# Six norms of a two-block transformer: the next layer's first weight unit in plain fp32 on tiles without the root

## The chip, the cores and the metric

One core of a Trainium2 chip runs the whole program in one launch. The metric is the device time of one execution in microseconds, the median of several runs.

## What is computed

The reference runs two blocks over x (256 tokens by 1024 features, fp32). Every sublayer begins with the same modulated norm, which is the place of the change:

```python
def rms_norm(x, g):
    y = xf * lax.rsqrt(jnp.mean(xf * xf, axis=-1, keepdims=True) + EPS)
    return y * g
def modulate(x, g, shift, scale):
    return rms_norm(x, g) * (1 + scale) + shift
def half_ffn(x, g, shift, scale, gate, w13, w2):
    return x + 0.5 * gate * swiglu(modulate(x, g, shift, scale), w13, w2)
```

The first block has, for each of two layers, a half feed-forward layer, a mixer (attention with a pooling branch in layer 0, a gated MLP over tokens, `mixer_c`, in layer 1) and another half feed-forward layer. The second block has a mixer (retention and chunk attention, `mixer_e`; stick-breaking attention, `mixer_o`) and a mixture of 16 experts, twice. The scales, shifts and gates come from c through two large modulation matrices, whose rows are summed beside the feed-forward layers.

## The kernel before

x and h lie features first: eight tiles (d = 0 to 7) of 128 features by 256 tokens. Weights arrive from HBM by a ring of four slots, in *units* of 1 MB (128 x 2048 fp32: eight k tiles by 256 output features). A feed-forward layer has 22 units, 11 up and 11 down (an up unit gives one 128-wide tile of each half of the SwiGLU).

**Split products.** For most layers the kernel multiplies in a rounded fp32 format (fp32r) in three parts: high weights by high h, high weights by low h, low weights by high h. ScalarE makes the high half of a unit (`split`, `split_in`, a copy into `FFN_HIGH`, `IN_HIGH`, `E_HIGH` or `O_HIGH`), VectorE the low half in the ring itself (`ring_low`, a subtraction). A unit is then 48 products of 128x256. Some units are multiplied as plain fp32, without a split: unit 0 of each output projection (`out_proj`, source `CAT,ring`).

**The norm between two layers.** The old layer's products end in PSUM; VectorE adds them into X, tile by tile (`x_updated`). ScalarE squares each tile (`sq_ready`), VectorE adds some of the squares (`ffn_sq_added` behind a feed-forward layer, `sq_added` behind an output projection), TensorE takes the mean over features with `mean1024` (`mean_square`, L934) and then runs eight products with the identity (`keep_busy`, L942). ScalarE makes the root by Ln and Exp (L1784, L1786; `rt_ready`). For each d VectorE makes H = X x NA x root (L2412), ScalarE adds the shift and rounds to `H_HIGH` (L1811), VectorE makes `H_LOW` (L2407; `h_low`), one tile behind. TensorE runs unit 0 k by k as tiles come (`lead_products`, L1103, or the first unit in `ffn`, L1043), then the other units in order.

**What sets the order.** Each engine runs its own list as written. On ScalarE unit n+2 is split while unit n runs; the splits of units 0 and 1 of the next layer stand in the last two units of the old one, and that of unit 2 stands behind the norm's eight tiles and a table load. VectorE's list has the low halves in the same places, and, beside feed-forward layers, the adds of modulation rows (`add_chunk`, L2465; their number per unit is the table `CHUNKS_AT`). SyncE issues a unit's load when the unit four before it is done. GpSimd does nothing but a few DMAs and memsets (L2303 to L2321).

The norms are numbered 0 to 9. Norm 2 stands behind the first output projection (ahead of the second feed-forward layer, `ffn(1)`), 3 between the second and third feed-forward layers, 4 ahead of `c_in`, 5 behind the projection `c_out`, 6 ahead of `e_in`, 8 behind the first mixture of experts, ahead of `o_in`. In `mixer_e` and `mixer_o` TensorE alternates half units with small steps of the attention (`half_unit`); the mean squares of the first query unit (L1384) stand behind the first half of unit 1.

Of the kernel before, what the change touches and what calls it, by code (L numbers as in the profile page):

```python
# [97 lines left out]
for _m in range(FT // 2 - 2):  # L98
# [260 lines left out]
def program(nc, x_in, cols_in, tabs_in, pool_w_in, w_sp_in, b_sp_in, router_in, router_b_in, rel_in,  # L359
            mod_w, mod_dual, mod_rows, up_w, down_w, lin_w, moe_w, ext_dram, out):  # L360
    with ExitStack() as ctx:
# [110 lines left out]
        hr_ready = sem("hr_ready")  # L472
        ld_cond, scales_ready = sem("ld_cond"), sem("scales_ready")
# [207 lines left out]
        O_HIGH = (IN_HIGH[1], rounded("O_HIGH", late_at, [P, UW])[:, :], IN_HIGH[0])  # L681
# [20 lines left out]
        def _(sp):  # L702
# [61 lines left out]
            def moe(l):  # L764
# [4 lines left out]
                for p, (q, i, w) in enumerate(MOE_ORDER):  # L769
# [9 lines left out]
                    if p == MOE_SLOTS - 1:  # L779
                        sp.wait_ge(xn_ready, KT * (8 + 2 * l))  # L780
# [70 lines left out]
        def _(pe):  # L851
# [91 lines left out]

            def spread_roots():
# [84 lines left out]
            def ffn(f):  # L1029

                norm_n, first = FFNS[f][0], UNIT0[f"ffn{f}"]
                for n, (kind, i) in enumerate(FFN_UNITS):
                    pe.wait_ge(w_low, SPLIT0[f"ffn{f}"] + n + 1)
                    high, low = ffn_high(f, n), ring_low[:, (first + n) % SLOTS, 0:UW]
                    if kind == "up":

                        pe.wait_ge(g_ready, FT * f + i - 1)
# [7 lines left out]
                        if i == 0:  # L1045
# [79 lines left out]
            def by_features(name, n, unit, tile, after):  # L1125
# [3 lines left out]
                def body(g, s, i):  # L1129
                    in_arrived(name, unit, g, s, i)  # L1130
                    wait(pe, lin_ready, i + (t0 - 3))
                    lead = isinstance(i, int) and i == 0 and unit == 0
                    if lead:
                        last = lead_products(name, after)
                    for c in range(0 if lead else 2):
# [18 lines left out]
            def out_proj(name, n):  # L1154
# [18 lines left out]

                pe.wait_ge(sq_added, (KT - 3) * (OUT_NORMS.index(n) + 1))
# [147 lines left out]
            def half_unit(name, units, after, i, c):  # L1322

                bank = 6 + i % 2
                if c == 0:
# [3 lines left out]
                if i == 0:  # L1329
                    last = lead_products(name, after, bank) if c == 0 else None  # L1330
# [3 lines left out]
                if last is not None and (c or i == 0):  # L1334
                    last.then_inc(unit_done, 1)
# [406 lines left out]
            for d in range(KT - 1):  # L1742
                mean_square(8, d)
            mean_square(8, KT - 1)
            keep_busy(8, 8)
# [5 lines left out]
        def _(act):  # L1751
# [13 lines left out]
            def norm(n):  # L1765
                N, base, shift, _, _, before = NORMS[n]
                load_table(EXP_LN if n else SQRT)
                if n == 8:
                    split_in("o_in", 0)
                for d in range(KT):  # L1770
# [6 lines left out]
                    if d in (3, 5) and n in (2, 5):  # L1777
                        split(FIRST_UNIT[n], d // 4)
# [13 lines left out]
                if n == 0:  # L1792
                    act.wait_ge(ext_stored, 16)
                for d in range(KT):
# [7 lines left out]
                    act.wait_ge(xn_ready, KT * n + d + 1)  # L1802
# [34 lines left out]
            def split_in(name, i):  # L1837
# [5 lines left out]
                act.wait_ge(unit_done, u - 3 if early else max(UNIT0[name], u - 1))  # L1843
# [39 lines left out]
            def ffn(f):  # L1883
# [5 lines left out]
                for n, (kind, i) in enumerate(FFN_UNITS):  # L1889
# [6 lines left out]
                    if kind == "up":  # L1896
# [104 lines left out]
            def mixer_c():  # L2001
                for t in range(4):
# [116 lines left out]
            def mixer_o():  # L2119

                def evacuate_o(i):

                    kind, c = O_UNITS[i]
                    act.wait_ge(unit_done, UNIT0["o_in"] + i + 1)
# [36 lines left out]
                split_o(1)  # L2161
# [140 lines left out]
        def _(pool):  # L2302
# [7 lines left out]
            pool.dma_start(ext_dram, ext).then_inc(ext_stored, 16)  # L2310
            pool.wait_ge(ext_stored, 16)
# [5 lines left out]

            pool.wait_ge(acc_steps, steps_after(N_GROUPS * GROUP_CHUNKS - 1))
            pool.dma_start(BIAS, bass.AP(ext_dram.tensor, 0, [[1, P], [512, 8], [1, S]])).then_inc(ld_ext, 16)
            pool.wait_ge(ld_ext, 16)  # L2320
            pool.memset(BIAS[CH:P, :, 3 * CH:S], -BIG).then_inc(bias_masked, 1)  # L2321


        @block.vector
        def _(dve):
# [16 lines left out]
            def norm_columns(n, part=slice(0, KT)):  # L2342
# [3 lines left out]
                for j in range(N // S):  # L2346
# [796 lines left out]
```

## Time and profile before

| | us |
|---|---|
| median of 3 runs | 2084.68 (2082.21 to 2088.2) |
| the profiled execution | 2079.22 |
| its span | 2077.3 |
| TensorE busy | 2022.6 (97%) |
| VectorE busy | 1109.8 (53%) |
| ScalarE busy | 706.6 (34%) |
| GpSimd busy | 6.7 (0%) |

Times in the rows further down are microseconds from the start of the span. A row of a timeline gives the start, the length, engine and line, the instruction with its output and inputs, a count where several follow each other, and in brackets how long the engine stood idle before it and what it waited for. TensorE's instructions overlap: a product's record is longer than the distance to the next. The products with the identity count as busy time. PEclk is the granted share of TensorE's clock: 1.00 is 2.4 GHz, 0.50 is 1.2 GHz.

### The profile page before, as it was taken

What the parts mean: (1) busy time and instruction counts of PE and PEld (TensorE: products, weight loads), DVE (VectorE), ACT (ScalarE), POOL (GpSimd) and SP (SyncE); (2) the same over time, 40 slices, a digit from 0 to 9 for tenths busy, and PEclk for the clock granted to TensorE, in tenths of its full rate; (3) what the DMA queues carried; (4) which work ended last, traced back from release to release, by engine and by line L of the source; (5) the groups of instructions that cost most, each with busy time, mean ns of one, the idle gap of its engine ahead of it and who ended that gap; (6) DMA issues with size and microseconds to landing.
All of it is one profiled execution on the core that took longest, in us unless ns stands there. A gap on an engine that the chain in (4) does not pass through costs nothing.

```text
span 2077.3 us, 30309 instructions
## 1 busy us (share of the span) xinstructions
PE 2022.6 (97%) x12686; PEld 1628.0 (78%) x12686; DVE 1109.8 (53%) x1460; ACT 706.6 (34%) x969; POOL 6.7 (0%) x16
## 2 busy tenths in 40 slices
PE   9999999998999999999899989999999999999998
PEld 7888888876999999999899988884445488844453
DVE  4896768425777776873687755451111254521111
ACT  4222232235543453444544455431111255411111
POOL 0000000000000000000000000000000000000000
PEclk9999999999999999999999999999999999999999
DMA  8676868540688768874488843369999732799997
GB/s 332 216 237 230 294 212 295 189 190 21 235 304 296 280 241 290 305 263 158 159 289 305 304 161 143 115 255 369 371 372 360 306 122 102 264 357 371 365 363 264
DMA packets 169726, 535.21 MB, mean 258 GB/s; under 512 B 12256, under 2 KB 81192, under 8 KB 143344
## 3 DMA queue, kind: packets, MB, share of 16 engines
q1 hardware_dynamic: 167904, 524.34, 69.6%
q0 software_dynamic: 944, 5.72, 0.7%
q10 hardware_dynamic: 736, 3.14, 0.4%
q8 instruction: 105, 1.72, 0.3%
q14 instruction: 37, 0.30, 0.0%
HBM read 532.08 MB, written 1.06 MB: 257 GB/s over the span
## 4 chain that ended last, share of the span: by engine, by line
PE 88%; DVE 6%; ACT 4%; issue 1%; DMA 1%; DVEq 0%; SPq 0%; ACTq 0%
PE PS L1043 17%; PE PS L1609 13%; PE PS L965 12%; PE PS L1115 7%; PE PS L1065 7%; PE PS L1628 7%; PE PS L1004 5%; PE PS L1170 5%; PE PS L1552 2%; PE PS L1576 2%; PE PS L862 1%; DVE ring_low L2426 1%; PE PS L934 1%; PE PS L912 1%; PE PS L1103 1%
## 5 line engine op out<-in xcount | busy, mean ns | idle before, releaser
L1043 PE MATMUL PS<-h_parts,FFN_HIGH 128*128 128x256 f32 x2112 | 383.1, 284 | 2.9 <-DVE h_parts L2407 2.9
L1043 PEld LDWEIGHTS PS<-h_parts,FFN_HIGH 128*128 128x128 f32 x2112 | 329.0, 192 | 3.7 <-issue 3.4
L1043 PE MATMUL PS<-h_parts,ring_low 128*128 128x256 f32 x1056 | 298.7, 283 | 0.0
L2434 DVE TENSOR_TENSOR ring_low<-ring,FFN_HIGH 128x2048 fp32r<-128x2048 f32 x99 | 226.8, 2291 | 42.6 <-ACT FFN_HIGH L1856 42.3
L2465 DVE SCALAR_TENSOR_TENSOR roots<-CB,cond_rows,roots 128x1024 f32<-128x1024 f32 x186 | 238.3, 1281 | 9.0
L1856 ACT ACTIVATE FFN_HIGH<-ring 128x2048 fp32r<-128x2048 f32 x99 | 189.0, 1909 | 105.3 <-DMA ring<-down_w 92.7
L1043 PEld LDWEIGHTS PS<-h_parts,ring_low 128*128 128x128 f32 x1056 | 202.6, 192 | 0.0
L1065 PE MATMUL PS<-GATED_HIGH,FFN_HIGH 128*128 128x256 f32 x528 | 149.4, 283 | 0.0
L1065 PE MATMUL PS<-GATED_LOW,FFN_HIGH 128*128 128x256 f32 x528 | 149.4, 283 | 0.0
L1065 PE MATMUL PS<-GATED_HIGH,ring_low 128*128 128x256 f32 x528 | 149.4, 283 | 0.0
L965 PE MATMUL PS<-h_parts,W_HIGH 128*128 128x512 f32 x352 | 138.9, 395 | 0.0
L965 PE MATMUL PS<-H_LOW,W_HIGH 128*128 128x512 f32 x352 | 137.7, 391 | 0.0
L965 PE MATMUL PS<-h_parts,ring_low 128*128 128x512 f32 x352 | 137.6, 391 | 0.0
L2986 DVE SCALAR_TENSOR_TENSOR SG<-SG,small,PS 128x256 f32<-128x256 f32 x40 | 19.2, 481 | 205.3 <-ACT SG L2216 205.3
L1609 PE MATMUL PS<-moe_ring,HX 128*64 128x512 f32 (+1 forms) x448 | 127.0, 594 | 0.0
L1609 PE MATMUL PS<-G,HX 128*64 128x512 f32 (+1 forms) x416 | 127.0, 595 | 0.0
L1609 PEld LDWEIGHTS PS<-moe_ring,HX 128*64 128x64 f32 (+1 forms) x448 | 44.7, 148 | 78.9 <-issue 78.7
L1609 PEld LDWEIGHTS PS<-G,HX 128*64 128x64 f32 (+1 forms) x416 | 44.5, 149 | 78.8 <-issue 78.7
L2978 DVE TENSOR_TENSOR YGL<-PS,YGH 128x512 fp32r<-128x512 f32 x40 | 26.0, 686 | 143.0 <-ACT YGH L2209 143.0
L1065 PEld LDWEIGHTS PS<-GATED_HIGH,FFN_HIGH 128*128 128x128 f32 x528 | 101.4, 192 | 0.0
L1065 PEld LDWEIGHTS PS<-GATED_LOW,FFN_HIGH 128*128 128x128 f32 x528 | 101.4, 192 | 0.0
L1065 PEld LDWEIGHTS PS<-GATED_HIGH,ring_low 128*128 128x128 f32 x528 | 101.4, 192 | 0.0
(380 smaller groups left out, 3873.7 us busy)
## 6 DMA issues: line engine op xcount, KB each, us to landing
CB<-mod_rows SPq DMA_DIRECT2D x192, 512.0 KB, 5.9
ring<-up_w SPq DMA_DIRECT2D x88, 1024.0 KB, 4.9
G<-moe_w SPq DMA_DIRECT2D x80, 1024.0 KB, 11.0
moe_ring<-moe_w SPq DMA_DIRECT2D x80, 1024.0 KB, 11.6
ring<-lin_w SPq DMA_DIRECT2D x55, 1024.0 KB, 4.8
ring<-down_w SPq DMA_DIRECT2D x43, 1024.0 KB, 5.8
X<-moe_w SPq DMA_DIRECT2D x32, 512.0 KB, 10.1
H<-moe_w SPq DMA_DIRECT2D x32, 512.0 KB, 10.7
```

The source lines that it names most:

```text
L965: return mm(PS[:, 2 * (i % 2) + h, :], a[:, k, h * P:(h + 1) * P], b[:, k, :], start=(k + j == 0), stop=(k == KT - 1 and j == 2), skip_gro ...
L1004: last = mm(PS[:, DOWN0_BANK[4 * half + d], :], a[:, t, d, :], b, start=(v % 6 + t + i == 0), stop=(final and t == len(tiles) - 1 and i == 2),
L1043: return mm(PS[:, i % 2, h * S:(h + 1) * S], a[:, k, h * P:(h + 1) * P], b[:, k, :], start=start, stop=(k == KT - 1 and j == 2), skip_grou ...
L1065: last = mm(PS[:, bank, half * S:(half + 1) * S], a[:, t, d, :], b[:, at, :], start=(j + p + half == 0), stop=(j == FT - 1 and p == 2), sk ...
L1115: last = mm(dst, a, b, start=(k + j == 0), stop=(k + j == KT + len(pairs) - 2))
L1170: last = mm(PS[:, i, c * S:(c + 1) * S], w[:, k, c * P:(c + 1) * P], x[:, k, :], start=(k + j == 0), stop=(k + j == KT + len(pairs) - 2))
L1552: last = mm(PS[:, n % 2, cut], h, LIST[k % 2][:, t, 0:wide], start=(t + m == 0), stop=(t + m == TT), skip_group_check=True)
L1609: last = mm(PS[c, 2 + g, :].rearrange("p (f n) -> p f n", f=2), HX[k % 2][:, d, m * CAP + c.start:m * CAP + c.stop], w.rearrange("p (f k) ...
L1628: last = mm(PS[c, n, :].rearrange("p (a n) -> p a n", a=2), GX[:, 2 * h + f, c], w[:, cut, :], start=(h + f == 0), stop=(h + f == 2), skip ...
L1856: af(ffn_high(f, n)[:, 0:width], ring[:, u % SLOTS, 0:width], ACT.Copy).then_inc(w_high, 1)
L2434: tt(ring_low[:, u % SLOTS, 0:width], ring[:, u % SLOTS, 0:width], ffn_high(f, n)[:, 0:width], ALU.subtract)\
L2465: stt(out=acc, in0=w, scalar=c, in1=acc, op0=ALU.mult, op1=ALU.add).then_inc(acc_steps, 1)
```

## The change

For norms 2, 3, 4, 5, 6 and 8 (`LEADS`) unit 0 of the layer behind the norm is no longer split. GpSimd, which had no such work, makes tiles X x NA *without the root* (`raw`, one `tensor_scalar` a tile) as X is updated, with the shift in a 257th column. TensorE multiplies them by the unit in the ring as plain fp32 (`lead`: 16 products of 128x257), with the mean squares placed between two of its k's (after three, four or six of eight) and no products with the identity. Root and shift are applied behind the product: VectorE multiplies both PSUM tiles by the root (`RAW`) and copies the two shift columns (`RAW_SHIFT`); ScalarE's evacuation adds the shift as its bias.

The units from 1 on are multiplied as before. Of their eight tiles of h VectorE now makes the even ones, and GpSimd the odd ones, raw tile times root (`xn_odd`); unit 1 is the one that runs k by k. Behind a feed-forward layer VectorE adds six squares instead of four, behind all updates (`squares_summed`). The splits of unit 0 are gone from ScalarE and VectorE, the one of `o_in`'s unit 1 stands where that of unit 0 stood, and `CHUNKS_AT` moves the row sums of a layer's first two units to the next two.

```diff
-    ([1] * 4 + [2, 1, 1] * 5 + [0, 2, 2] + [2, 1, 1] * 3 + [0, 0], []),
+    ([0, 0, 2, 2] + [2, 1, 1] * 5 + [0, 2, 2] + [2, 1, 1] * 3 + [0, 0], []),
...
+LEADS = {2: "ffn1", 3: "ffn2", 4: "c_in", 5: "ffn3", 6: "e_in", 8: "o_in"}
+LEAD_BANK = {n: 0 if n == 8 else 4 for n in LEADS}
...
+            def lead(n):
+                name, before = LEADS[n], NORMS[n][5]
+                u, made = UNIT0[name], (KT + 2) * LEAD_AT[n]
+                arrived(u)
+                if n in AFTER_DOWN:
+                    pe.wait_ge(x_updated, UPDATES[before] - KT + 4)
+                w = slot(u)
+                means_at = 2 if n in OUT_NORMS else 5 if n == 8 else 3
+                for k in range(KT):
+                    pe.wait_ge(raw_tiles, made + 2 + k + 1)
+                    for c in range(2):
+                        last = mm(PS[:, LEAD_BANK[n] + c, 0:S + 1], w[:, k, c * P:(c + 1) * P], raw_tile(n, k), start=(k == 0),
+                                  stop=(k == KT - 1), skip_group_check=True)
+                    if k == means_at:
...
+                        mean_square(n, 0)
+                        mean_square(n, KT - 2)
+                        mean_square(n, KT - 1)
+                last.then_inc(unit_done, 1)
...
                     last.then_inc(unit_done, 1)
                     sums(f, n)
-                pe.wait_ge(ffn_sq_added, 3 * f)
-                mean_square(AFTER_DOWN[f], 0)
-                for d in range(4, KT):
-                    mean_square(AFTER_DOWN[f], d)
-                keep_busy(AFTER_DOWN[f], 8)
+                lead(AFTER_DOWN[f])
...
-                act.wait_ge(unit_done, u - 3 if early else max(UNIT0[name], u - 1))
+                act.wait_ge(unit_done, u - 3 if early else UNIT0[name] if i <= 2 else u - 1)
...
-                    if kind == "up":
+                    if n == 0:
+                        act.wait_ge(raw_taken, 2 * LEAD_AT[FFNS[f][0]] + 2)
+                        af(SG[:, 0, 0:S], RAW[:, 0, :], ACT.Silu, bias=RAW_SHIFT[:, 0:1]).then_inc(silu_ready, 1)
+                    elif kind == "up":
...
+            def raw(n):
+                base, shift, before = NORMS[n][1], NORMS[n][2], NORMS[n][5]
+                at = base + shift * KT
+                pool.wait_ge(scales_ready, 4 + LEAD_AT[n] + 1)
+                for d in range(KT):
+                    pool.wait_ge(x_updated, UPDATES[before] - (KT - 1 - d))
+                    if d == 0:
+                        most, final = raw_shifts(n)
+                        pool.tensor_copy(most, M[:, at:at + KT - 1, 0:1]).then_inc(raw_tiles, 1)
+                        pool.tensor_copy(final, M[:, at + KT - 1, 0:1]).then_inc(raw_tiles, 1)
+                    pool.tensor_scalar(raw_tile(n, d)[:, 0:S], X[:, d, 0:S], NA[:, n, 0, d:d + 1], None, ALU.mult)\
+                        .then_inc(raw_tiles, 1)
+                pool.wait_ge(rt_ready, n + 1)
+                pool.wait_ge(raw_tiles, (KT + 2) * (LEAD_AT[n] + 1))
+                for d in range(1, KT, 2):
+                    pool.tensor_tensor(H[:, d, 0:S], raw_tile(n, d)[:, 0:S], NORM_R[:, 0:S], ALU.mult).then_inc(xn_odd, 1)
...
-                    for j in range(N // S):
+                    for j in range(0 if n in LEADS and d % 2 else N // S):
...
+                if n in LEADS:
+                    dve.wait_ge(unit_done, UNIT0[LEADS[n]] + 1)
+                    banks = slice(LEAD_BANK[n], LEAD_BANK[n] + 2)
+                    ts(RAW_SHIFT, PS[:, banks, S], 0.125 if n == 8 else 1.0, None, ALU.mult).then_inc(raw_taken, 1)
+                    tt(RAW, PS[:, banks, 0:S], NORM_R[:, 0:S].unsqueeze(1).to_broadcast([P, 2, S]), ALU.mult)\
+                        .then_inc(raw_taken, 1)
```

The lists of two engines at norm 3 show where things now stand. ScalarE before, from the split of the third feed-forward layer's unit 1 (`FFN_HIGH_56`) to that of unit 2 (`FFN_HIGH_57`); `CAT` holds the squares, `G` the root, `h_parts` the high tiles:

```order
L1856 ACTIVATE FFN_HIGH_56<-ring 128x2048
L1757 ACT_TABLE_LOAD
L1774 ACTIVATE CAT<-X 128x256 x8
L1784 ACTIVATE G<-PS,eps 128x256
L1786 ACTIVATE G<-G 128x256
L1811 ACTIVATE h_parts<-H,M 128x256 x8
L1757 ACT_TABLE_LOAD
L1856 ACTIVATE FFN_HIGH_57<-ring 128x2048
L1898 ACTIVATE SG<-PS 128x256
```

The same stretch of ScalarE now:

```order
L1917 ACTIVATE FFN_HIGH_56<-ring 128x2048
L1813 ACT_TABLE_LOAD
L1830 ACTIVATE CAT<-X 128x256 x8
L1840 ACTIVATE G<-PS,eps 128x256
L1842 ACTIVATE G<-G 128x256
L1872 ACTIVATE h_parts<-H,M 128x256 x8
L1813 ACT_TABLE_LOAD
L1917 ACTIVATE FFN_HIGH_57<-ring 128x2048
L1961 ACTIVATE SG<-SG,small 128x256
```

Nothing moved there: the split of unit 2 keeps its place behind the eight tiles and the table load; the SiLU behind it reads `RAW` instead of PSUM. VectorE before, from the low half of unit 1 to that of unit 2:

```order
L2434 TENSOR_TENSOR ring_low<-ring,FFN_HIGH_56 128x2048
L2542 SCALAR_TENSOR_TENSOR X<-PS,HG,X 128x256 x6
L2528 TENSOR_TENSOR CAT<-CAT 128x256 x3
L2542 SCALAR_TENSOR_TENSOR X<-PS,HG,X 128x256 x2
L2348 SCALAR_TENSOR_TENSOR NA<-M,cols 128x8
L2412 SCALAR_TENSOR_TENSOR H<-X,NA,G 128x256 x2
L2407 SCALAR_TENSOR_TENSOR h_parts<-H,M,h_parts 128x256
...
L2407 SCALAR_TENSOR_TENSOR h_parts<-H,M,h_parts 128x256 x2
L2434 TENSOR_TENSOR ring_low<-ring,FFN_HIGH_57 128x2048
```

VectorE now:

```order
L2552 TENSOR_TENSOR ring_low<-ring,FFN_HIGH_56 128x2048
L2456 SCALAR_TENSOR_TENSOR NA<-M,cols 128x8
L2669 SCALAR_TENSOR_TENSOR X<-PS,HG,X 128x256 x8
L2655 TENSOR_TENSOR CAT<-CAT 128x256 x5
L2523 SCALAR_TENSOR_TENSOR H<-X,NA,G 128x256
L2518 SCALAR_TENSOR_TENSOR h_parts<-H,M,h_parts 128x256
...
L2518 SCALAR_TENSOR_TENSOR h_parts<-H,M,h_parts 128x256 x3
L2535 TENSOR_SCALAR small<-PS 128x2
L2536 TENSOR_TENSOR SG<-PS,G 128x2x256
L2552 TENSOR_TENSOR ring_low<-ring,FFN_HIGH_57 128x2048
```

The columns NA moved ahead of the updates, the adds of squares behind all eight of them and from three to five; every second tile of h is gone, and the evacuation of the raw unit stands ahead of unit 2's low half.

## Rows read from the trace of the kernel before

**Rows 1.** The page: busy us, share of the span, instructions.

```profile
PE 2022.6 (97%) x12686; PEld 1628.0 (78%) x12686; DVE 1109.8 (53%) x1460; ACT 706.6 (34%) x969; POOL 6.7 (0%) x16
```

**Rows 2.** Timeline of TensorE, 732.6 to 740.2: start, length, what, [idle before].

```profile
734.82 2.43 PE L934 MATMUL PS<-CAT,tabs 128*128 128x256 f32 x10 [1.78 <-DVE CAT L2528]
...
740.00 0.47 PE L1043 MATMUL PS<-h_parts,FFN_HIGH 128*128 128x256 f32 x2 [0.97 <-DVE h_parts L2407]
```

**Rows 3.** Timeline of ScalarE, 726 to 758.

```profile
737.79 0.42 ACT L1786 ACTIVATE G<-G 128x256 f32<-128x256 f32 x1
...
744.25 0.51 ACT L1811 ACTIVATE h_parts<-H,M 128x256 fp32r<-128x256 f32 x1 [0.28 <-DVE H L2412]
...
746.07 1.92 ACT L1856 ACTIVATE FFN_HIGH<-ring 128x2048 fp32r<-128x2048 f32 x1
...
752.15 0.39 ACT L1898 ACTIVATE SG<-PS 128x256 f32<-128x256 f32 x1 [1.06 <-PE PS L1043]
...
757.91 0.39 ACT L1898 ACTIVATE SG<-PS 128x256 f32<-128x256 f32 x1 [2.76 <-PE PS L1043]
```

**Rows 4.** Timeline of VectorE, 728.3 to 751.

```profile
730.59 2.44 DVE L2542 SCALAR_TENSOR_TENSOR X<-PS,HG,X 128x256 f32<-128x256 f32 x6
732.94 0.94 DVE L2528 TENSOR_TENSOR CAT<-CAT 128x256 f32<-128x256 f32 x2
...
748.02 2.29 DVE L2434 TENSOR_TENSOR ring_low<-ring,FFN_HIGH 128x2048 fp32r<-128x2048 f32 x1 [2.74 <-ACT FFN_HIGH L1856]
```

**Rows 5.** Groups by line: count | busy us, mean ns | idle before.

```profile
L1170 PE MATMUL PS<-CAT,ring 128*128 128x256 f32 x128 | 28.7, 382 | 5.5 <-DVE CAT L2691 3.1 <-DVE CAT L2774 1.5 <-ACT CAT L1976 0.5
...
L2321 POOL MEMSET CB<- 64x512 f32 x1 | 0.5, 520 | 6.9 <-DMA CB<-ext_dram 6.9
```

**Rows 6.** Timelines of TensorE and ScalarE behind the first output projection.

```profile
535.50 0.59 PE L934 MATMUL PS<-G,tabs 128*128 128x256 f32 x2
...
538.36 0.42 ACT L1786 ACTIVATE G<-G 128x256 f32<-128x256 f32 x1
...
552.74 0.39 ACT L1898 ACTIVATE SG<-PS 128x256 f32<-128x256 f32 x1 [1.07 <-PE PS L1043]
```

**Rows 7.** Timelines of VectorE, TensorE and ScalarE ahead of e_in.

```profile
1222.24 2.44 DVE L2542 SCALAR_TENSOR_TENSOR X<-PS,HG,X 128x256 f32<-128x256 f32 x6
...
1226.12 3.87 PE L934 MATMUL PS<-CAT,tabs 128*128 128x256 f32 x10 [3.01 <-DVE CAT L2528]
...
1247.05 0.40 PE L1115 MATMUL PS<-h_parts,E_HIGH 128*128 128x256 f32 x2
...
1237.53 2.57 ACT L1757 ACT_TABLE_LOAD   x2
```

**Rows 8.** Timelines of TensorE, ScalarE and VectorE ahead of o_in.

```profile
1654.26 3.72 PE L934 MATMUL PS<-SG,tabs 128*128 128x256 f32 x16 [1.59 <-ACT SG L1774]
...
1658.53 0.42 ACT L1786 ACTIVATE G<-G 128x256 f32<-128x256 f32 x1
...
1677.10 0.60 ACT L2130 ACTIVATE G<-PS 128x512 f32<-128x512 f32 x1 [5.72 <-PE PS L1115]
...
1667.33 2.29 DVE L2426 TENSOR_TENSOR ring_low<-ring,O_HIGH 128x2048 fp32r<-128x2048 f32 x1 [1.31 <-ACT O_HIGH L2138]
```

**Rows 9.** Waits of TensorE by line: us in total, times, longest.

```profile
PE PS L1315 <- DVE G L2687: 4.4, 1, 4.4
PE PS L1170 <- DVE CAT L2691: 3.1, 1, 3.1
...
PE PS L1115 <- DVE ring_low L2426: 2.6, 1, 2.6
```

**Rows 10.** Windows: length, busy us (count) of PE, PEld, DVE, ACT, POOL, PEclk, DMA.

```profile
990.51:993.51 3.00, 3.00 (x14) 3.00 (x15) 1.62 (x5) 0.63 (x1) 0.00 (x0) 0.50 0.00 0
998.88:1002.30 3.42, 3.42 (x16) 3.03 (x17) 3.42 (x2) 3.42 (x2) 0.00 (x0) 1.00 0.00 0
1669.67:1672.67 3.00, 3.00 (x14) 3.00 (x15) 3.00 (x2) 1.71 (x1) 0.00 (x0) 0.50 0.50 208
```

More of the change, by code:

```diff
@@ L243 @@
     H_TILE0.append(H_TILE0[-1] + (0 if _n in H_SPLIT0 else KT * _norm[0] // S))
+XN0 = [0]
+for _n in range(len(NORMS)):
+    XN0.append(XN0[-1] + (KT // 2 if _n in LEADS else KT))
 AFTER_DOWN = (1, 3, 4, 6)
@@ L1129, in body @@
                 def body(g, s, i):
+                    known = isinstance(i, int) and unit == 0
+                    if known and i == 0 and after in LEADS:
+                        return
                     in_arrived(name, unit, g, s, i)
                     wait(pe, lin_ready, i + (t0 - 3))
[L1132 to L1135, printed above, removed]
+                    first = known and i == int(after in LEADS)
+                    if first:
+                        last = first_products(name, after, i, i)
+                    for c in range(0 if first else 2):
                         last = in_products(name, unit + i, s, PS[:, (tile + s) % 4, c * S:(c + 1) * S], False,
@@ L1333, in half_unit @@
                                        slice(c * P, (c + 1) * P))
-                if last is not None and (c or i == 0):
+                if last is not None and (c or i == 1):
                     last.then_inc(unit_done, 1)
@@ L1741, in _ @@
             moe(0)
[L1742 to L1745, printed above, removed]
+            lead(8)
             mixer_o()
@@ L1911, in evacuate @@
             def evacuate(name, tile, unit, dst, func=ACT.Copy, scale=1.0, reverse=False):
-                if name in SPLIT0 and unit + 1 < dict(UNITS)[name] and (unit or name == "o_in"):
+                if name in SPLIT0 and 2 <= unit < dict(UNITS)[name] - 1:
                     split_in(name, unit + 1)
@@ L2001, in mixer_c @@
             def mixer_c():
-                for t in range(4):
+                split_in("c_in", 2)
+                act.wait_ge(raw_taken, 2 * LEAD_AT[4] + 2)
+                for c in range(2):
+                    last = af(C_U[:, c, :], RAW[:, c, :], ACT.Gelu_apprx_tanh, bias=RAW_SHIFT[:, c:c + 1])
+                last.then_inc(lin_ready, 1)
+                for t in range(1, 4):
                     evacuate("c_in", t, t, C_U[:, 2 * t:2 * t + 2, :], func=ACT.Gelu_apprx_tanh)
@@ L2123, in evacuate_o @@
                     kind, c = O_UNITS[i]
+                    if i == 0:
+                        act.wait_ge(raw_taken, 2 * LEAD_AT[8] + 2)
+                        for c in range(2):
+                            last = af(O_QK[:, c, :], RAW[:, c, :], ACT.Identity, scale=0.125, bias=RAW_SHIFT[:, c:c + 1])
+                        last.then_inc(lin_ready, 1)
+                        return
                     act.wait_ge(unit_done, UNIT0["o_in"] + i + 1)
@@ L2414, in norm @@
                                    op0=ALU.mult, op1=ALU.mult)
-                    last.then_inc(xn_ready, 1)
+                    if n not in LEADS or d % 2 == 0:
+                        last.then_inc(xn_ready, 1)
                     if d and n in H_SPLIT0:
```

148 lines of the change are left out of this document (104 added, 44 removed).

## The prediction

> **What bounds the kernel now.** First the page: TensorE is busy for 97% of the span [rows 1], so time is won only where it stands still or does work that nobody needs. Then the timeline of one of the six norms, the one between the second feed-forward layer and the third, engine by engine [rows 2 to 4]. TensorE's last product is over 1.78 us ahead of 734.82, at 733.04 (the next could have been issued at 732.9). It then waits for the sum of squares, runs the mean squares from 734.82, spends time on products with the identity, and starts unit 0 of the next layer at 740.00 [rows 2]. Unit 1 is over where the SiLU that waits for it starts, at 752.15 [rows 3]. So from 732.9 to 752.0, 19.1 us, TensorE does two units; one unit takes 5.76 us (757.91 less 752.15 [rows 3]). The reader should see a second thing in these rows: what stands behind the root. The root is ready at 737.79 + 0.42 = 738.21. ScalarE makes the eighth high tile of h until 744.76, loads a table, and only then splits the weights of unit 2, from 746.07 to 747.99 [rows 3]; VectorE's low half of them follows until 750.31 [rows 4]. Unit 2 is thus ready 12.1 us behind the root, 1.7 us before TensorE asks for it. That slack decides what the change is worth.
>
> **The change, part by part.** (1) Unit 0 as a plain fp32 product. In the trace 128 records of plain fp32, 128x256, take 28.7 us [rows 5]: 0.224 us each, two records to a product, so 16 products take 16 x 2 x 0.224 = 7.2 us, against 5.76 for a split unit. Three mean-square products stand within (6 x 0.224 = 1.34 us). From its start L0, TensorE is through unit 0 and unit 1 at L0 + 7.2 + 1.34 + 5.76 = L0 + 14.3, if nothing starves it. For the norm above that is 732.9 + 14.3 = 747.2, 4.8 us earlier than before. The identity products cost nothing before and give nothing now, since TensorE was waiting beside them.
>
> (2) The root. Behind a feed-forward layer the five adds of squares now come behind all eight updates of X: 730.59 + 8 x 0.40 = 733.85 (six updates in 2.44), then five adds at 0.49 (two in 0.94), so 736.3 [rows 4]. TensorE reaches the mean squares after four of eight k's, at 732.9 + 4 x 0.9 = 736.5. Before, the root is there 738.21 - 734.82 = 3.4 us behind the first of ten records [rows 2, 3]; with four records fewer (0.9 us) it comes 2.5 us behind, at 739.0, 0.8 us later than 738.21. Behind an output projection the means come after three k's: 535.5 + 2.7 + 2.5 = 540.7 against 538.36 + 0.42 = 538.8 [rows 6], 1.9 us later.
>
> (3) The tiles of h. VectorE makes four tiles instead of eight, GpSimd the odd four. Before, the eighth high tile is ready 744.76 - 738.21 = 6.55 us behind the root [rows 3]. With four fewer instructions and the same one-ahead order (a product, the high tile, the low tile, each at about 0.4) I count 5.85 us, 0.7 less, if a GpSimd tile takes under 1.3 us and does not hold up VectorE. The trace has no such instruction. The nearest row is a memset, 512 columns in 0.52 us [rows 5]: 256 columns in one pass are 0.26 us, in three passes (two inputs, one output) 0.78. That lies under 1.3, and under the 0.9 us in which TensorE takes a raw tile. For the raw tiles, the shift columns and the semaphores of GpSimd I therefore charge nothing; what hides them is TensorE's own pace.
>
> (4) What is late next. Unit 2's weights are still split behind the root, the eight tiles and the table load. The diff takes the wait on earlier units off this split but leaves its place. So unit 2 is ready 12.1 - 0.7 = 11.4 us behind the root. In the norm above: 739.0 + 11.4 = 750.4, while TensorE is free at 747.2. It waits 3.2 us and starts unit 2 at 750.4 instead of 752.0: **1.6 us won**, not 4.8. The c_in norm has the same layout and an evacuation less ahead of that split; I take 1.5. Behind the first output projection: 540.7 + 11.4 = 552.1 against 552.6 (the SiLU at 552.74 [rows 6]): 0.5, with TensorE waiting 2.3 us; norm 5, behind the other projection, the same 0.5.
>
> (5) The norm ahead of e_in. Before, TensorE idles 3.01 us up to 1226.12 and then needs 3.87 us for ten mean-square records that take 2.43 elsewhere [rows 2, 7]: its clock was down. Now the first four updates free the banks at 1222.24 + 1.7 = 1223.95, unit 0 starts there, the sums end at 1227.95, the root comes 2.5 later, at 1230.4. Behind it stand the tiles (5.85), two table loads (2.57 [rows 7]) and unit 2's split (1.9 and, on VectorE, 2.4), so unit 2 can start at 1243.2; the raw unit's evacuation, square and mean square fit in beside that last step. Before, it starts at 1247.05 [rows 7]. Won: 3.8. TensorE, through unit 1 at 1227.95 + 1.34 + 3.6 + 5.76 = 1238.7, waits for the square until about 1242.3, 3.6 us.
>
> (6) The norm ahead of o_in. Before, the root is there at 1658.95, unit 1's split ends 10.7 us later at 1669.62, and unit 1, 5.76 of work, is over only at 1677.10 [rows 8], again at a low clock [rows 10]. Now unit 1 is split ahead of the norm. The old products end at 1654.26 - 1.59 = 1652.67 [rows 8]; with means after six k's (5.4) the root comes at 1652.6 + 5.4 + 2.5 = 1660.5. Unit 1 starts 740.00 - 738.21 = 1.8 behind the root, as unit 0 did [rows 2], and ends at 1668.0. Unit 2 takes the place that unit 1 had: ready at 1660.5 + 10.7 - 0.7 = 1670.5. Before, it starts at 1677.0. Won: 6.5, with a wait of 2.5.
>
> (7) Chunks of the row sums move from the first two units of a layer to the next two. VectorE sits out 2.74 us ahead of unit 2's split [rows 4], and ffn3's first units carried two chunks each before, so two chunks fit beside a unit. Nothing.
>
> Sum: 1.6 + 1.5 + 0.5 + 0.5 + 3.8 + 6.5 = **14.4 us won**.
>
> (8) The clock takes part of it. Four idle stretches of TensorE in the stages that run dense exceed 2.5 us: 4.4, 3.1 and 2.6 [rows 9] and 3.0 [rows 7]. Behind three of them the clock was low: granted at 0.50, the level of 1.2 GHz, behind those of 4.4 and 2.6 [rows 10], and seen in the 3.87 us behind that of 3.0; behind that of 3.1 it stays at 1.00 [rows 10]. Such a stretch costs some 1.5 us (3.87 less 2.43 [rows 2, 7]; 7.4 less 5.76 [rows 8] is 1.6). The change makes six waits of 2.3 to 3.6 us ahead of unit 2, where it removes two of these. I let four of six fall: 6.0 us. Net: 14.4 - 6.0 = 8.4 us.
>
> **The rivals.** *GpSimd and VectorE take turns (slower or no change).* Place: the eight tiles behind the root and the adds of squares. If no GpSimd instruction runs beside a VectorE instruction that reads two SBUF tensors, the twelve VectorE instructions at 0.4 and four GpSimd tiles at about 0.65 alternate. I count the eighth high tile 7.3 us behind the root instead of 5.85: 1.45 on all six norms, 8.7; the adds lose some 0.6 in three, 1.8. The win falls to 14.4 - 10.5 = 3.9, all six waits grow to 3.7 and more, and with five low clocks (7.5) it ends 3.6 us **slower**. It decides from 1.15 us of delay a norm (8.4 less one more low clock of 1.5, shared among six). For it: 12 x 0.4 is 4.8 us of the 5.85, so there is little room beside. Against it: no row shows the two side by side, since GpSimd is hardly used. The Trainium skill's page "SBUF — State Buffer", section "Who interferes with whom", states this rule: a VectorE instruction with two SBUF inputs and a GpSimd instruction that reads SBUF exclude each other for a whole instruction. By that rule this rival would be the forecast; no run here shows it yet.
>
> *The waits ahead of unit 2 leave the clock up.* For: the stretch of 3.1 us did, and five of the six new ones are no longer than some 3.2. Then all 14.4 us stay won.
>
> *GpSimd is too slow.* Place: the raw tiles that unit 0 eats, and the odd tiles of h. At 2 us a tile the fourth raw tile delays the means by 2 to 4 us in four norms and the eighth tile of h comes 2.5 us late in six: 4 x 3 + 6 x 2.5 = 27 worse, 18 slower than before. It decides from about 1.5 us a tile, nearly six times the memset's 0.26.
>
> **How the numbers follow.** The profiled execution took 2079.2 us (span 2077.3); the median of the runs is 2084.7, 5.5 above it. Forecast: 2079.2 - 8.4 = 2070.8, on the median's scale 2084.7 - 8.4 = **2076.3**, say 2076 (chance 0.45). Turns: 2084.7 + 3.6 = 2088 (0.32). Clock stays up: 2084.7 - 14.4 = 2070 (0.11). Slow GpSimd: about 2103, less where the tile is nearer to 1.5 us (0.12). The range leaves out the last and the edges: 2068 to 2091. A measurement of this kernel tells 0.3%, 6.3 us, from no change. Faster by more: three quarters of the forecast's chance and the 0.11, 0.44. Within: the rest of the forecast and two thirds of the turns, 0.34. Slower: the rest of the turns and the slow GpSimd, 0.22.
>
> **What would show it.** In the changed profile: TensorE's timeline of a norm without an idle stretch between the old layer and unit 0, 32 plain records of about 0.224 us, and one idle stretch of 2 to 4 us just ahead of unit 2, ended by VectorE's low half of its weights. The root 0.8 and 1.9 us later by the two kinds of norm. The eighth high tile 5.9 us behind the root (free) or 7 and more (turns), with VectorE's tiles above 0.48. GpSimd's tiles at 0.3 to 0.8. A granted clock of 0.50 behind some of the six waits. The prediction is wrong if unit 2 finds its weights ready, if TensorE waits for raw tiles, or if GpSimd stretches the tiles of h.

## The result, and the profile after

The changed kernel takes 2086.68 us (median of 20 runs, 2084.51 to 2093.51); the kernel before, beside it, 2081.76 (median of 20, 2075.01 to 2088.2). The ratio is 1.0024, interval 1.0013 to 1.0035: slower by a quarter of a per cent, where 8 us less was forecast. The profiled execution took 2089.55, its span 2087.8.

The page, first section (against [rows 1]):

```profile
PE 2024.2 (97%) x12472; PEld 1621.8 (78%) x12472; DVE 1107.7 (53%) x1453; ACT 694.9 (33%) x966; POOL 83.1 (4%) x100
```

TensorE has 214 matmuls fewer, and the busy time has not fallen. To see why, follow norm 3 again. Timeline of TensorE (against [rows 2]):

```profile
739.10 3.63 PE L982 MATMUL PS<-SG,ring 128*128 128x257 f32 x16
743.05 1.56 PE L959 MATMUL PS<-CAT,tabs 128*128 128x256 f32 x6 [0.32 <-DVE CAT L2655]
...
747.85 0.48 PE L1099 MATMUL PS<-h_parts,FFN_HIGH 128*128 128x256 f32 x2
...
758.24 0.50 PE L1099 MATMUL PS<-h_parts,FFN_HIGH 128*128 128x256 f32 x2 [3.44 <-DVE ring_low L2552]
```

There is no wait ahead of unit 0 any more: its products (`SG,ring`) begin at 739.10, right behind the old layer. The means stand at 743.05, unit 1 begins at 747.85 and is over at 754.80. Then TensorE stands still for 3.44 us until VectorE's low half of unit 2 is there. ScalarE behind the root, and VectorE (against [rows 3, 4]):

```profile
745.15 0.42 ACT L1842 ACTIVATE G<-G 128x256 f32<-128x256 f32 x1
...
751.73 0.91 ACT L1872 ACTIVATE h_parts<-H,M 128x256 fp32r<-128x256 f32 x2 [0.55 <-DVE H L2523]
...
753.95 1.91 ACT L1917 ACTIVATE FFN_HIGH<-ring 128x2048 fp32r<-128x2048 f32 x1
```

```profile
740.09 2.90 DVE L2655 TENSOR_TENSOR CAT<-CAT 128x256 f32<-128x256 f32 x5
745.67 0.48 DVE L2523 SCALAR_TENSOR_TENSOR H<-X,NA,G 128x256 f32<-128x256 f32 x1 [2.68 <-ACT G L1842]
746.73 0.97 DVE L2518 SCALAR_TENSOR_TENSOR h_parts<-H,M,h_parts 128x256 fp32r<-128x256 f32 x1 [0.58 <-ACT h_parts L1872]
747.63 0.95 DVE L2523 SCALAR_TENSOR_TENSOR H<-X,NA,G 128x256 f32<-128x256 f32 x1
...
749.77 0.47 DVE L2523 SCALAR_TENSOR_TENSOR H<-X,NA,G 128x256 f32<-128x256 f32 x1
...
755.89 2.29 DVE L2552 TENSOR_TENSOR ring_low<-ring,FFN_HIGH 128x2048 fp32r<-128x2048 f32 x1 [2.07 <-ACT FFN_HIGH L1917]
```

The root is ready at 745.15 + 0.42 = 745.57. The eighth high tile is ready at 751.73 + 0.91 = 752.64, 7.07 us behind it; then come the table, unit 2's high half until 755.86 and its low half until 758.18, 12.6 us behind the root, where it was 12.1 and the forecast had 11.4. What holds the tiles up is in GpSimd's timeline:

```profile
737.86 6.83 POOL L2413 TENSOR_SCALAR SG<-X,NA 128x256 f32<-128x256 f32 x7
744.66 0.92 POOL L2413 TENSOR_SCALAR work<-X,NA 128x256 f32<-128x256 f32 x1
745.74 2.56 POOL L2418 TENSOR_TENSOR H<-SG,G 128x256 f32<-128x256 f32 x3
748.26 0.91 POOL L2418 TENSOR_TENSOR H<-work,G 128x256 f32<-128x256 f32 x1
```

GpSimd makes its odd tiles from 745.74 to 749.17. In that time a VectorE tile takes 0.95 to 0.97 us; the one at 745.67, which starts ahead of it, and those from 749.77 on take 0.47 to 0.48. Over the whole kernel (groups by line: count, busy us, mean ns; first GpSimd's raw and odd tiles, then VectorE's two kinds of tile, which took 478 and 480 ns in the kernel before):

```profile
L2413 POOL TENSOR_SCALAR G<-X,NA 128x256 f32<-128x256 f32 x21 | 25.7, 1236 | 18.4 <-DVE X L2717 18.3
...
L2418 POOL TENSOR_TENSOR H<-SG,G 128x256 f32<-128x256 f32 x9 | 7.7, 879 | 0.4
```

```profile
L2523 DVE SCALAR_TENSOR_TENSOR H<-X,NA,G 128x256 f32<-128x256 f32 x56 | 28.7, 556 | 21.7 <-ACT G L1842 21.7
...
L2518 DVE SCALAR_TENSOR_TENSOR h_parts<-H,M,h_parts 128x256 fp32r<-128x256 f32 x48 | 26.7, 572 | 6.2 <-ACT h_parts L1872 6.2
```

The means of 556 and 572 mix tiles of both lengths. It goes the other way round too. In norm 5 a raw tile of GpSimd meets a 2.4 us split on VectorE, and takes 2.51 us instead of 0.93:

```profile
1035.62 2.40 DVE L2552 TENSOR_TENSOR ring_low<-ring,FFN_HIGH 128x2048 fp32r<-128x2048 f32 x1
```

```profile
1036.31 2.51 POOL L2413 TENSOR_SCALAR work<-X,NA 128x256 f32<-128x256 f32 x1
```

The wait of norm 3 is no single case. Waits of TensorE by line (total, times, longest; L1099 is a feed-forward layer, L1167 c_in and o_in, L1443 the first mean squares inside e_in, whose wait ends with ScalarE's square and not with a low half):

```profile
PE PS L1099 <- DVE ring_low L2552: 10.8, 3, 3.7
PE PS L1167 <- DVE ring_low L2544: 5.7, 2, 3.4
...
PE PS L1443 <- ACT roots L2128: 3.9, 1, 3.9
```

Windows behind these waits (length, busy us and count of PE, PEld, DVE, ACT, POOL, granted clock, DMA share and GB/s):

```profile
557.85:561.26 3.41, 3.41 (x18) 3.41 (x17) 3.41 (x4) 2.61 (x4) 0.00 (x0) 0.50 0.72 293
759.23:762.65 3.42, 3.42 (x18) 3.42 (x18) 3.42 (x4) 2.29 (x3) 0.00 (x0) 0.50 0.65 267
960.62:964.03 3.41, 3.41 (x18) 3.41 (x18) 1.80 (x1) 0.00 (x0) 0.00 (x0) 0.50 0.00 0
1052.78:1056.19 3.41, 3.41 (x17) 3.41 (x18) 3.41 (x5) 2.81 (x4) 0.00 (x0) 0.50 0.84 344
1257.58:1260.99 3.41, 3.41 (x15) 3.04 (x14) 2.51 (x3) 3.35 (x5) 0.00 (x0) 0.50 0.00 0
1683.74:1689.74 6.00, 3.74 (x32) 3.56 (x32) 5.70 (x3) 4.77 (x5) 0.00 (x0) 1.00 0.50 175
```

Behind five of the six waits the granted clock is 0.50, which is 1.2 GHz; behind that of o_in it stays at 1.00. What a norm won and lost is read from SyncE's queue, since the load of a unit is issued when the unit four before it is done. Norm 3, the kernel before and then the changed one; the three issues mark the end of the old layer, of unit 1 and of unit 2:

```profile
733.07 0.33 SPq L712 DMA_DIRECT2D ring<-up_w  x1
...
752.15 0.34 SPq L712 DMA_DIRECT2D ring<-up_w  x1
...
757.91 0.34 SPq L712 DMA_DIRECT2D ring<-up_w  x1
```

```profile
739.29 0.33 SPq L737 DMA_DIRECT2D ring<-up_w  x1
...
754.83 0.34 SPq L737 DMA_DIRECT2D ring<-up_w  x1
...
765.78 0.34 SPq L737 DMA_DIRECT2D ring<-up_w  x1
```

Before, unit 1 ends 752.15 - 733.07 = 19.1 us behind the old layer, now 15.5: 3.5 us won. Unit 2 ends 24.8 behind it before, now 26.5: 1.7 us lost. The same for all six (for norm 5, where this queue held other loads, from the SiLUs of the kernel before; the old layer's end at norm 8 from TensorE's last product):

| norm | end of unit 1 against before | TensorE idle ahead of unit 2 | clock behind | end of unit 2 against before |
|---|---|---|---|---|
| 2 | -2.9 | 3.67 | 0.50 | +2.5 |
| 3 | -3.5 | 3.44 | 0.50 | +1.7 |
| 4 | -3.3 | 3.44 | 0.50 | +1.9 |
| 5 | -2.9 | 3.69 | 0.50 | +2.5 |
| 6 (e_in) | -7.5 | 3.86 | 0.50 | -1.0 |
| 8 (o_in) | -6.2 | 2.26 | 1.00 | -3.7 |

So 26 us were won by the end of unit 1, and one unit later all of it was gone, and 4 us more. The rest of the distance between the two profiled executions (10.5) arose away from the norms, above all by low clocks in stages that the change doesn't touch; the medians lie 4.9 apart.

### The profile page after: what moved, and what is told of

Its sections match the earlier page's. It is cut to its first block, busy times and chain, and to the rows that moved or that the text cites. A ratio compares the mean times of both kernels' runs of the same rounds, so it can differ in the third digit from the quotient of the medians.

```text
span 2087.8 us, 29976 instructions
## 1 busy us (share of the span) xinstructions
PE 2024.2 (97%) x12472; PEld 1621.8 (78%) x12472; DVE 1107.7 (53%) x1453; ACT 694.9 (33%) x966; POOL 83.1 (4%) x100
## 4 chain that ended last, share of the span: by engine, by line
PE 86%; DVE 6%; ACT 5%; DMA 2%; issue 1%; POOL 0%; DVEq 0%; SPq 0%; ACTq 0%; POOLq 0%
PE PS L1099 17%; PE PS L1668 13%; PE PS L1015 12%; PE PS L1121 7%; PE PS L1687 7%; PE PS L1167 7%; PE PS L1054 5%; PE PS L1225 5%; PE PS L1611 2%; PE PS L1635 2%; DVE ring_low L2544 1%; PE PS L887 1%; PE PS L959 1%; DMA ring<-mod_w 1%; DVE H L2523 1%
## 5 line engine op out<-in xcount | busy, mean ns | idle before, releaser
L1099 PE MATMUL PS<-h_parts,FFN_HIGH 128*128 128x256 f32 x2016 | 370.0, 286 | 11.5 <-DVE ring_low L2552 10.8
L1099 PEld LDWEIGHTS PS<-h_parts,FFN_HIGH 128*128 128x128 f32 x2016 | 318.0, 194 | 12.7 <-DVE ring_low L2552 11.4
L1099 PE MATMUL PS<-h_parts,ring_low 128*128 128x256 f32 x1008 | 287.3, 285 | 0.0
L2552 DVE TENSOR_TENSOR ring_low<-ring,FFN_HIGH 128x2048 fp32r<-128x2048 f32 x96 | 220.1, 2293 | 37.8 <-ACT FFN_HIGH L1917 37.6
L1917 ACT ACTIVATE FFN_HIGH<-ring 128x2048 fp32r<-128x2048 f32 x96 | 183.3, 1909 | 100.4 <-DMA ring<-down_w 93.7
L1099 PEld LDWEIGHTS PS<-h_parts,ring_low 128*128 128x128 f32 x1008 | 195.7, 194 | 0.0
## 6 DMA issues: line engine op xcount, KB each, us to landing
G<-moe_w SPq DMA_DIRECT2D x80, 1024.0 KB, 11.4
```

The costliest lines, as they stand in the source:

```text
L1099: return mm(PS[:, i % 2, h * S:(h + 1) * S], a[:, k, h * P:(h + 1) * P], b[:, k, :], start=start, stop=(k == KT - 1 and j == 2), skip_grou ...
L1917: af(ffn_high(f, n)[:, 0:width], ring[:, u % SLOTS, 0:width], ACT.Copy).then_inc(w_high, 1)
L2552: tt(ring_low[:, u % SLOTS, 0:width], ring[:, u % SLOTS, 0:width], ffn_high(f, n)[:, 0:width], ALU.subtract)\
```

## The experiments

Three suspects: the place of unit 2's split (theory A), GpSimd beside VectorE (B), the clock behind the waits (C). The first four kernels ran together; the kernel before took 2082.48 beside them.

**split_ahead.** On ScalarE, and likewise on VectorE behind the adds of squares:

```diff
                     if d == 5 and n in (2, 5):
                         split(FIRST_UNIT[n], 1)
+                    if d == 5 and n in LEADS:
+                        split_ahead(n)
...
-                    if n + 2 < units:
+                    if n == 0:
+                        pass
+                    elif n + 2 < units:
                         split(f, n + 2)
```

> All six norms: the split of unit 2 (ScalarE's high half, VectorE's low half) stands ahead of the root, behind the sixth square on ScalarE and behind the adds of squares on VectorE. Behind an output projection unit 1's low half moves in front of it, and in norm 5 two buffers change places. Everything is still computed. Theory A (the win of unit 0 is made, and given back in the wait for unit 2's split behind root, tiles and table load): in the changed kernel TensorE idles 3.67, 3.44, 3.44, 3.69, 3.86 and 2.26 us there, 20.4 in sum, and five low clocks of some 1.6 us follow, 8. Of the idle time about 3 us stay (e_in still waits for its first roots, o_in for its first tile), so 2086.7 - 17 - 8 = some 2062 us, no idle stretch over 2 us ahead of unit 2 of a feed-forward layer or of c_in, and the granted clock at 1.00 through units 2 and 3. Theory B (GpSimd and VectorE hold each other up and that sets the time): unit 1, which eats the tiles, ends later by what VectorE's split now takes, and the gain stays under 8 us, 2079 or more.

Measured: 2067.49, ratio 0.9928 (0.9909 to 0.9947), 19 us below the changed kernel. Ahead of unit 2 of the feed-forward layers and of c_in no stretch of 1.4 us or more is left; in e_in 2.31 stay, and the clock is at 0.50 for 3.4 us behind them. The place of the split was the limit: A holds. At the six norms unit 2 now ends 18.9 us earlier than in the kernel before, by the reading of the table. It fell 5 us short of A's number, and the timeline of ScalarE in norm 3 shows where:

```profile
739.46 0.42 ACT L1844 ACTIVATE G<-G 128x256 f32<-128x256 f32 x1
...
742.53 1.31 ACT L1874 ACTIVATE h_parts<-H,M 128x256 fp32r<-128x256 f32 x3 [1.53 <-POOL H L2427]
...
746.80 0.91 ACT L1874 ACTIVATE h_parts<-H,M 128x256 fp32r<-128x256 f32 x2 [0.55 <-DVE H L2532]
```

The root is there at 739.88, the eighth high tile at 747.71, 7.8 us later. ScalarE waits 1.53 us for GpSimd's first odd tile, since GpSimd is still busy with raw tiles (seven took 8.41 us, beside the split that VectorE now runs there, and 6.83 in the changed kernel), and unit 1, which eats the tiles, starves. So B is in it too.

**tiles_by_vector.**

```diff
-                for d in range(1, KT, 2):
-                    pool.tensor_tensor(H[:, d, 0:S], raw_tile(n, d)[:, 0:S], NORM_R[:, 0:S], ALU.mult).then_inc(xn_odd, 1)
...
-                    for j in range(0 if n in LEADS and d % 2 else N // S):
+                    for j in range(N // S):
```

> The changed kernel, but VectorE makes all eight tiles of h again; GpSimd makes only the raw tiles. Everything is still computed. Theory B (GpSimd's tiles beside VectorE double VectorE's, 0.48 to 0.97 us, and so cost more than they save): VectorE's tiles are back at 0.48, the eighth high tile is ready 6.5 us behind the root instead of 7.1 to 7.4, unit 2 is ready 0.6 to 0.9 us earlier at each norm, 4 us in sum: 2082 to 2083. The forecast's own step 3 (GpSimd's tiles cost nothing and save 0.7 a norm): 0.7 x 6 = 4 us slower, 2091. Theory A is not touched: the idle stretch ahead of unit 2 stays at 2.5 to 3.2 us, with most of the low clocks.

Measured: 2087.47, ratio 1.0024 (1.0011 to 1.0037), as the changed kernel. In the trace all of VectorE's tiles are back at their length, and the eighth high tile of norm 3 is ready 747.87 - 741.32 = 6.55 us behind the root, as before the change (groups of VectorE, then ScalarE):

```profile
L2514 DVE SCALAR_TENSOR_TENSOR H<-X,NA,G 128x256 f32<-128x256 f32 x80 | 35.4, 478 | 21.7 <-ACT G L1842 21.7
...
L2509 DVE SCALAR_TENSOR_TENSOR h_parts<-H,M,h_parts 128x256 fp32r<-128x256 f32 x48 | 23.0, 479 | 2.2 <-ACT h_parts L1867 2.2
```

```profile
740.90 0.42 ACT L1842 ACTIVATE G<-G 128x256 f32<-128x256 f32 x1
...
747.36 0.51 ACT L1867 ACTIVATE h_parts<-H,M 128x256 fp32r<-128x256 f32 x1 [0.28 <-DVE H L2514]
```

So what B says of the engines holds, and the time is no better than the changed kernel's, where B had 4 us less; the forecast's 4 us slower don't come either. At norms 3, 4 and 6 unit 1 now ends so much earlier that TensorE waits longer (3.89, 3.90, 4.32 us; 3.02 at norms 2 and 5), also longer than the 2.5 to 3.2 expected. The mean granted clock of the runs fell from 0.988 to 0.985 (medians), which is 0.003 x 2087 = 6 us of work of TensorE, about what the tiles can have given. The trace is of an execution of 2082.03 us, 5.4 below the median, at a clock of 0.987; in it unit 2 does end 6.0 us earlier over the six norms than in the changed kernel's trace. That the clock took this back in the other executions is argued from their mean clock alone; the last experiment fills the waits.

**both.** The two edits together.

> Split of unit 2 ahead of the root, and VectorE makes all eight tiles of h. Everything is still computed. Theory A: as the split ahead alone, some 2062, within 3 us either way, since with unit 2 ready the tiles only have to keep the pace of unit 1 (0.72 us a tile). Theory B: the two gains add, so this is faster than the split ahead alone by 4 us or more.

Measured: 2059.67, ratio 0.9892 (0.9874 to 0.9910): 1.1% faster than the kernel before, and 7.8 us below split_ahead. This is the answer to B that the second kernel couldn't give: with unit 2 out of the way the tiles are what unit 1 waits for. The traces show 4.6 us of the 7.8 at the norms (23.5 us earlier than in the kernel before, against 18.9); where the rest comes from they don't settle. A's "within 3 us" missed. Root and eighth high tile of norm 3, 6.54 us apart:

```profile
737.45 0.42 ACT L1844 ACTIVATE G<-G 128x256 f32<-128x256 f32 x1
...
743.90 0.51 ACT L1869 ACTIVATE h_parts<-H,M 128x256 fp32r<-128x256 f32 x1 [0.28 <-DVE H L2523]
```

Over the six norms unit 2 ends 3.1, 4.2, 3.9, 3.1, 4.4 and 4.9 us earlier than in the kernel before. In o_in something new is late, as in split_ahead: TensorE stands 2.18 us inside unit 0 for a raw tile. GpSimd needs 10.52 us for seven raw tiles, where VectorE runs two splits on end (TensorE, VectorE, GpSimd):

```profile
1646.12 1.14 PE L982 MATMUL PS<-G,ring 128*128 128x257 f32 x4 [2.18 <-POOL G L2417]
...
1640.59 2.57 DVE L2543 TENSOR_TENSOR ring_low<-ring,O_HIGH 128x2048 fp32r<-128x2048 f32 x1
1643.08 2.28 DVE L2543 TENSOR_TENSOR ring_low<-ring,IN_HIGH 128x2048 fp32r<-128x2048 f32 x1
...
1635.55 10.52 POOL L2417 TENSOR_SCALAR G<-X,NA 128x256 f32<-128x256 f32 x7
```

**busy_wait.**

```diff
+            def spin(products, bank):
+                for _ in range(products):
+                    mm(PS[:, bank, 0:P], tab("ident"), tab("ident"), start=True, stop=True)
...
+                    if n == 2:
+                        spin(14, 0)
                     pe.wait_ge(w_low, SPLIT0[f"ffn{f}"] + n + 1)
```

> The changed kernel with 14 products of 128x128 with the identity (some 0.24 us each, 3.4 us) in the wait ahead of unit 2 at norms 2 to 6; they write to a bank that the next unit overwrites. Theory C (the idle wait costs a second time, as the clock falls to 0.50 behind it): granted clock 1.00 behind these five norms, where it fell to 0.50 for 3.4 us each, 1.5 to 1.7 us won at each: 2086.7 - 8 = 2078.5. Rival (the clock falls after these stages whatever TensorE does in the wait): drops stay, 2086 to 2088.

Measured: 2077.99, ratio 0.9982 (0.9970 to 0.9994), 8.7 us below the changed kernel. Timeline of TensorE in norm 3 (28 records of dummies, then unit 2), and two of the windows behind:

```profile
750.23 3.29 PE L971 MATMUL PS<-tabs 128*128 128x128 f32 x28
753.84 0.50 PE L1105 MATMUL PS<-h_parts,FFN_HIGH 128*128 128x256 f32 x2 [0.32 <-DVE ring_low L2562]
```

```profile
753.50:757.00 3.50, 3.18 (x27) 3.17 (x27) 3.50 (x6) 2.65 (x4) 0.00 (x0) 1.00 1.01 417
...
1249.00:1253.00 4.00, 3.88 (x27) 3.10 (x26) 3.10 (x3) 3.94 (x6) 0.00 (x0) 1.00 0.00 0
```

The same wait, filled, leaves the clock at 1.00 behind all five norms. By the reading of the table unit 2 ends 1.4 to 1.5 us earlier at norms 2 to 5 and 2.1 at e_in, 8.0 in sum. Of e_in's 2.1, 1.1 is there by the end of unit 1 already, ahead of the filled wait (no wait of 0.72 us for a raw tile in this execution), so some 7 us belong to the clock. C holds, its rival is out. Filling a wait with useless products makes this change faster than the kernel before by 0.2%.

**before_split_ahead** (beside it and the next one the kernel before took 2080.0). The edit of split_ahead in the kernel before:

> The kernel before, with the split of unit 2 moved ahead of the root at norms 3, 4 and 6 alone (the three where its buffer is free). Unit 0 stays split, no raw tiles, GpSimd as before. Everything is still computed. Theory A (the place of unit 2's split is a limit only when unit 0 goes ahead as a plain product): in the kernel before unit 2 is ready 1.7 us before TensorE asks for it in norm 3, so the move gives nothing: within 3 us of before, 2080 to 2085. Rival D (the 15 to 23 us that the two kernels with the split ahead won come from that move itself): half of the norms should give half of it, 2075 or less.

Measured: 2081.11, ratio 0.9999 (0.9985 to 1.0012). Nothing, so D is out, as far as three norms show it: there the earlier split is worth nothing while unit 0 waits for the norm. What this can't give is seen in norm 3: TensorE still waits for the sums ahead of the means, and its clock was then low in them as well (3.98 us against 2.43 in [rows 2]):

```profile
736.62 3.98 PE L934 MATMUL PS<-CAT,tabs 128*128 128x256 f32 x10 [1.86 <-DVE CAT L2540]
```

**late_raw_by_scalar.** Behind the squares on ScalarE, and on GpSimd only the tiles ahead of these:

```diff
+                if n in LEADS:
+                    act.wait_ge(scales_ready, 4 + LEAD_AT[n] + 1)
+                    for d in range(BY_POOL[n], KT):
+                        af(raw_tile(n, d)[:, 0:S], X[:, d, 0:S], ACT.Copy, scale=NA[:, n, 0, d:d + 1]).then_inc(raw_late, 1)
```

> Split of unit 2 ahead of the root and all eight tiles of h by VectorE, and now ScalarE makes the last two raw tiles (three at o_in) in the time in which it waits for the mean squares; GpSimd makes six (five). Everything is still computed. Theory E (a VectorE split of 2.3 us keeps GpSimd's raw tiles waiting, and unit 0 with them): the idle stretch of 2.17 us inside unit 0 of o_in and that of 0.56 us in e_in go, and with the first the low clock behind it (1.6): 2059.7 - 4.3 = 2055.4. Rival (GpSimd is not what unit 0 waits for there): unchanged, 2059 to 2061.

Measured: 2061.05, ratio 0.9902 (0.9882 to 0.9922), the same as both. What E says of o_in is there: five raw tiles in 4.78 us, over before VectorE's splits begin, and no stretch of 2 us inside unit 0, where TensorE waits 0.33 us for ScalarE's first raw tile (TensorE, then GpSimd):

```profile
1647.80 1.13 PE L988 MATMUL PS<-G,ring 128*128 128x257 f32 x4 [0.33 <-ACT G L1846]
...
1641.52 4.78 POOL L2427 TENSOR_SCALAR G<-X,NA 128x256 f32<-128x256 f32 x5
```

Unit 2 of o_in ends 6.1 us earlier than in the kernel before, in both 4.9. The total doesn't show it. In this execution the first mixture of experts, which the edit leaves alone, ran for 17.0 us at the lower clock (both: 6.8 there); one window of three:

```profile
1371.90:1378.70 6.80, 6.80 (x34) 6.80 (x34) 3.58 (x14) 0.00 (x0) 0.00 (x0) 0.50 0.33 139
```

Whether the edit brought that about, by when it lets that stage begin, or chance did, stays open; for the total the run is inconclusive.

**busy_wait_tiles_by_vector** (the kernel before beside it: 2082.53).

> The changed kernel with both single edits that leave unit 2's split where it is: VectorE makes all eight tiles of h, and TensorE runs 16 products with the identity in the wait ahead of unit 2 at norms 2 to 6, so that the clock is out of the account. Everything is still computed. Theory B' (GpSimd's tiles cost 0.6 us a norm behind the root; alone, that gain was eaten because the longer idle wait kept the clock low for longer): 0.6 x 6 = 3.6 us below the kernel with the products alone (2078.0), 2074 to 2075. Rival (the tiles of h don't set when unit 2 is ready, and the gain never was there): 2078 again, 2077 to 2079.

Measured: 2076.17, ratio 0.9973 (0.9959 to 0.9986), against 0.9982 (0.9970 to 0.9994) with the products alone: 1.8 us, between the two numbers, and the intervals overlap. The trace is clearer: at norms 2 to 5 unit 2 comes 0.5 to 0.6 us earlier than in busy_wait, as B' says, and the clock is up behind all of them. At e_in the raw tiles came late in this execution (TensorE waits 1.79 us for one, as the weights of unit 1 arrived late), which loses 1.3; at o_in unit 2 comes 2.3 earlier, but there the clock differs between the two. B' is borne out at the norms and not settled in the total.

## Why the forecast missed, step by step

(1) Unit 0 and unit 1. Without a wait ahead of unit 0, as forecast: right at norms 2 to 5; at e_in and o_in TensorE stood 0.72 and 0.59 us for the first raw tile. In norm 3 through unit 1 at the old layer's end + 15.5, not 14.3: 0.32 us went to the sum of squares and 0.70 to a late tile of h.

(2) The root. 745.57 - 739.10 = 6.5 us behind the old layer in norm 3 (forecast 6.1), 5.0 in norm 2 (5.2). Near enough, but the five adds of squares, which run beside GpSimd's raw tiles, took 2.90 us where I had 2.45.

(3) The tiles, **the step that failed**. "If a GpSimd tile takes under 1.3 us and does not hold up VectorE": the first half held (odd tiles 0.79 to 0.91 in the mean of a group, a raw tile alone 0.92), the second not. I charged nothing and counted 5.85 us to the eighth high tile; it was 7.07 to 7.38 at the six norms. By VectorE alone it is 6.55. So handing over the odd tiles saved nothing and cost 0.5 to 0.8 us a norm, where I had 0.7 saved: over six norms 8.2 us, of the 10.4 that are missing in the sum below. The bound of 0.26 to 0.78 for a GpSimd tile, from the memset, was low too. The rival of the two engines in turns named 7.3.

(4) The wait ahead of unit 2 came where it was forecast, at norms 2 to 5 ended by VectorE's low half, 3.4 to 3.7 us instead of 2.3 to 3.2, and split_ahead shows that it is the limit. But the win at these norms, 4.1 in sum, was none: with the clock kept up (busy_wait) unit 2 there ends 0.3 to 1.0 us later than in the kernel before.

(5), (6) e_in and o_in: 3.1 and 3.7 us won (the first again from busy_wait), of 3.8 and 6.5. In o_in the root comes 8.9 us behind the old layer instead of 7.9, and unit 1 waits 1.7 us for its first tile.

Sum before the clock: 3.1 + 3.7 less 2.8 at norms 2 to 5 is 4.0, where I had 14.4. The rival's sum is 3.9; that the two meet so closely is partly luck, since 1.1 of e_in's 3.1 is of another execution.

(7) The row sums: no new wait appears beside them.

(8) The clock. It was to fall behind four of six waits, at 1.5 us each; it fell behind five, at some 1.4 (7.0 in sum, 8.0 with e_in's 1.1). Mechanism and price right, the count one short. 4.0 won less 8.0 is 4 us slower; the medians say 4.9. The rival gave 2088. The time lies inside the range that I gave only because the range took in this rival.

The Trainium skill's page "SBUF — State Buffer", section "Who interferes with whom", has the rule behind (3): a VectorE instruction with two SBUF inputs and a GpSimd instruction that reads SBUF share a port that one of them holds for a whole instruction. The traces agree: a VectorE tile grows from 0.48 to 0.97 us beside GpSimd's odd tiles, a raw tile of GpSimd from 0.93 to 2.51 beside a split. I gave it a chance of 0.32 because no row showed it, although both operand patterns stood in the diff; a rule stated for just these operands should have been the forecast.

## What to carry to other kernels

When work on the bottleneck engine is made independent of a slow chain, list everything else that still hangs behind that chain, weights included, and move it in the same edit: with unit 2's split ahead of the root the change became a gain of 0.7%, and of 1.1% with the odd tiles back on VectorE as well. Work given to GpSimd beside two-input VectorE instructions was not free for either engine here; price both sides. And a new idle stretch of TensorE may be paid twice, by the clock behind it: behind five waits of 3.44 to 3.86 us some 1.4 us more each.

## What was not expected of the hardware

GpSimd takes 0.92 us for a 128x256 fp32 tile with one tensor input while VectorE is idle, longer than for a product of two tensors beside VectorE (0.79 to 0.91 in the mean of a group). A useless product with the identity is worth its time in such a wait: 14 of them give back some 1.4 us at 1.00 instead of 0.50. Which waits bring the clock down isn't their length alone: behind 3.44 us it fell, behind 3.02 (norms 2 and 5 in tiles_by_vector) and 2.26 (o_in) it didn't; but behind the same wait of 2.26 us in o_in of busy_wait it did. A wait of 2.33 us in layer 0's mixer, which no edit touches and which all nine traces have, was followed by 0.50 in seven of them and not in two.
